# Stick-breaking sums over keys from high and low parts, in one-pass products

### What does this kernel compute?

```python
def stick_breaking(q, k, v):
    for t0 in range(0, s_len, Q_BLOCK):            # Q_BLOCK = 128, s_len = 256
        t1 = t0 + Q_BLOCK
        z = einsum('bhtd,bhsd->bhts', q[:, :, t0:t1], k[:, :, :t1]) * scale
        visible = arange(t1)[None, :] < arange(t0, t1)[:, None]
        log_keep = where(visible, log_sigmoid(-z), 0.0)
        log_between = cumsum(log_keep, axis=3, reverse=True) - log_keep
        w = where(visible, exp(log_sigmoid(z) + log_between), 0.0)
        outs.append(einsum('bhts,bhsd->bhtd', w, v[:, :, :t1]))
```

### What does the change do?

`keep` is split on DVE after the mask: a copy to fp32r gives `keep_hi`, and a subtraction gives `keep_lo`. PE then sums with fp32r products of the two parts. The triangle product runs over all 384 columns of a head at once, for both parts, and the product with ones over the 128 columns of the later keys, for both parts. Triangle and ones are held in fp32r (`after_r`, and one column `one_r` that is read 128 times). Their places come from tiles that are idle in this stage, and the mLSTM row parts `er_parts`, `cm_parts` and `head_rows` move to other tiles; POOL clears them and writes the two fp32r constants.

```diff
-        er_parts, cm_parts, head_rows = wh[:, 0], wh[:, 1], wh[:, 2, 0:ML_H]
+        flat_hi, flat_lo = (w[:].rearrange("p a t -> p (a t)") for w in (wh, wl))
+        er_parts, cm_parts = key_rows[:], flat_hi[:, 0:S]
+        two_heads = lambda t: t.rearrange("p (h n) -> p h n", h=2)
+        keep_hi, keep_lo = two_heads(flat_hi[:, S:4 * S]), two_heads(flat_lo[:, 0:3 * S])
+        after_r, one_r, head_rows = flat_lo[:, 768:896], flat_lo[:, 896:897], flat_lo[:, 900:900 + ML_H]
...
-                    POOL.memset(wh[:, 0:2].bitcast(f32), 0.0).then_inc(sem("ml_rows_cleared"), 1)
+                    POOL.memset(er_parts.bitcast(f32), 0.0)
+                    POOL.memset(cm_parts.bitcast(f32), 0.0).then_inc(sem("ml_rows_cleared"), 1)
...
                     POOL.wait_ge(*after("block2_constants_loaded", 80))
+                    POOL.memset(one_r.bitcast(f32), 1.0)
+                    POOL.tensor_copy(after_r, c2["after"])
...
                     o = ps[:, 4 + hh, :]
-                    mm(o[:, 0:S], c2["after"], keep[:, hh, 0:S], True, False)
-                    mm(o[:, P:S], ones[:], keep[:, hh, S:COLS], False, False)
-                    mm(o[:, S:COLS], c2["after"], keep[:, hh, S:COLS], False, False)
+                    for n, part in enumerate((keep_hi, keep_lo)):
+                        mm(o[:, 0:COLS], after_r, part[:, hh, :], n == 0, False)
+                    for part in (keep_hi, keep_lo):
+                        mm(o[:, P:S], one_r.to_broadcast([P, P]), part[:, hh, S:COLS], False, False)
...
                 V.after()
-                DVE.tensor_tensor(diag, diag, c2["sb_keep"]...,
-                                  ALU.mult).then_inc(sem("sb_keep_made"), 1)
+                V(DVE.tensor_tensor(diag, diag, c2["sb_keep"]...,
+                                    ALU.mult))
+                V.after()
+                V(DVE.tensor_copy(keep_hi, keep))
+                V.after()
+                DVE.tensor_tensor(keep_lo, keep, keep_hi.bitcast(f32), ALU.subtract).then_inc(sem("sb_keep_made"), 1)
```

More of the change, by code:

```diff
@@ L2162, in sb_keep @@
                 V.after()
-                DVE.tensor_tensor(diag, diag, c2["sb_keep"].unsqueeze(1).unsqueeze(1).to_broadcast([P, 2, 2, P]),
-                                  ALU.mult).then_inc(sem("sb_keep_made"), 1)
+                V(DVE.tensor_tensor(diag, diag, c2["sb_keep"].unsqueeze(1).unsqueeze(1).to_broadcast([P, 2, 2, P]),
+                                    ALU.mult))
[3 more added lines that the diff above has]
+                DVE.tensor_tensor(keep_lo, keep, keep_hi.bitcast(f32), ALU.subtract).then_inc(sem("sb_keep_made"), 1)
             def sb_argument(g):
```

### What does the profiler show before the change?

One profiled execution on the slowest core, in us unless ns is written; L12 is line 12 of the kernel. 1 busy time (PEld: TensorE's weight loads), 2 busy tenths in 40 slices (PEclk: granted clock), 3 DMA queues, 4 the chain that ended last, 5 costly groups with the idle time before them and its releaser, 6 DMA issues.

```text
span 1283.7 us, 17155 instructions
## 1 busy us (share of the span) xinstructions
PE 1272.9 (99%) x7018; PEld 1079.0 (84%) x7018; DVE 987.0 (77%) x1274; ACT 648.0 (50%) x621; POOL 105.6 (8%) x141
## 2 busy tenths in 40 slices
PE   9999999999999999999999999999999999999998
PEld 6878888888789888988888888888888888888887
DVE  6657789889877885699989899997576666666663
ACT  6555563444455555455565555655554444444441
POOL 0101200000030100000000010101120000000000
PEclk9999999999999999999999999999999999999999
DMA  9525389996453153567777689899998777777860
GB/s 379 188 79 197 122 313 418 383 369 225 178 214 132 66 206 139 165 209 246 236 230 238 229 263 290 289 313 293 340 361 325 290 289 286 289 286 291 291 231 33
DMA packets 113726, 318.30 MB, mean 248 GB/s; under 512 B 7280, under 2 KB 74096, under 8 KB 92016
## 3 DMA queue, kind: packets, MB, share of 16 engines
q1 hardware_dynamic: 94944, 247.98, 54.3%
q0 software_dynamic: 18416, 68.17, 14.8%
q10 hardware_dynamic: 288, 1.05, 0.2%
HBM read 282.56 MB, written 34.61 MB: 247 GB/s over the span
## 4 chain that ended last, share of the span: by engine, by line
PE 93%; DVE 4%; ACT 2%; issue 0%; POOL 0%; DVEq 0%; ACTq 0%
PE psum L528 91%; PE psum L531 2%; DVE slab_lo L1726 1%; ACT arena L1416 1%; DVE arena L2039 0%; ACT slab_hi L1277 0%; ACT arena L1318 0%; ACT arena L1300 0%; DVE arena L2003 0%; DVE residual L2495 0%; POOL statistics L475 0%; DVE arena L2493 0%; DVE statistics L1947 0%; DVE arena L2049 0%; DVE columns L2019 0%
## 5 line engine op out<-in xcount | busy, mean ns | idle before, releaser
L1726 DVE TENSOR_TENSOR slab_lo<-slab_raw,slab_hi 128x2048 fp32r<-128x2048 f32 x206 | 469.5, 2287 | 177.2 <-ACT slab_hi L1277 177.2
L1277 ACT ACTIVATE slab_hi<-slab_raw 128x2048 fp32r<-128x2048 f32 x206 | 392.8, 1912 | 230.4 <-PE psum L528 226.2
L528 PE MATMUL psum<-slab_hi,x_parts 128*128 128x512 f32 x1520 | 480.6, 392 | 1.8 <-ACT x_parts L1324 0.9
L528 PE MATMUL psum<-x_parts,slab_hi 128*128 128x512 f32 (+1 forms) x1344 | 418.9, 370 | 0.0
L528 PEld LDWEIGHTS psum<-slab_hi,x_parts 128*128 128x128 f32 x1520 | 285.4, 188 | 64.1 <-issue 4.5
L528 PE MATMUL psum<-x_parts,slab_lo 128*128 128x256 f32 x1184 | 329.8, 279 | 0.0
L528 PE MATMUL psum<-slab_lo,x_parts 128*128 128x512 f32 x760 | 295.9, 389 | 0.0
L528 PEld LDWEIGHTS psum<-x_parts,slab_hi 128*128 128x128 f32 x1344 | 241.8, 188 | 44.8 <-DVE arena L2137 0.2
L528 PEld LDWEIGHTS psum<-x_parts,slab_lo 128*128 128x128 f32 x1184 | 223.2, 189 | 0.0
L528 PEld LDWEIGHTS psum<-slab_lo,x_parts 128*128 128x128 f32 x760 | 142.8, 188 | 28.7 <-issue 0.2
L528 PE MATMUL psum<-slab_hi,weighted_hi 128*128 128x512 f32 x296 | 115.9, 392 | 0.1
(11 more groups left out here) (288 smaller groups left out, 1035.5 us busy)
## 6 DMA issues: line engine op xcount, KB each, us to landing
slab_raw<-in_ex_u SPq DMA_DIRECT2D x128, 512.0 KB, 5.5
slab_raw<-in_ex_v SPq DMA_DIRECT2D x64, 1024.0 KB, 5.7
arena<-in_w_ada SPq DMA_DIRECT2D x24, 1024.0 KB, 7.0
slab_raw<-in_w_gu SPq DMA_DIRECT2D x22, 1024.0 KB, 7.2
slab_raw<-in_w_in SPq DMA_DIRECT2D x21, 1024.0 KB, 8.3
hidden_store<-arena POOLq DMA_DIRECT2D x32, 512.0 KB, 6.0
arena<-hidden_store POOLq DMA_DIRECT2D x32, 512.0 KB, 5.3
arena<-gates_store POOLq DMA_DIRECT2D x32, 512.0 KB, 6.5
```

The lines of the kernel that those rows point to most:

```text
L528: return PE.matmul(out, lhsT, rhs, start=start, stop=stop)
L1277: ACTE.activation(slab_hi[:, slot, :], raw[:, slot, :], ACT.Copy).then_inc(hi_made[slot], 1)
L1726: DVE.tensor_tensor(slab_lo[:, slot, :], raw[:, slot, :], slab_hi[:, slot, :].bitcast(f32), ALU.subtract).then_inc(lo_made[slot], 1)
```

### What were the times without the change?

| | us |
|---|---|
| median of 3 runs | 1285.18 (1284.82 to 1285.27) |
| profiled execution | 1285.03 |
| its span | 1283.7 |
| PE busy | 1272.9 (99%) |
| DVE busy | 987.0 (77%) |
| ACT busy | 648.0 (50%) |
| POOL busy | 105.6 (8%) |

### What was predicted before the run?

At the last group DVE's argument, not PE, sets outputs(3): 3 x 1.58 - 0.64 - 0.68 - 0.35 = 3.05, rounded on the way 3.07 us. Added to 1285.03 us: 1288.10; with 0.15 for the median, 1288.2 us; range 1286.0 to 1290.0.

### Did it help?

Run time stayed within half a per cent, up by 0.24%.

The changed kernel takes 1288.54 us (median of 11 runs, 1287.86 to 1289.62) beside 1285.50 us for the kernel before on the same chip (11 runs, 1284.82 to 1286.07): ratio 1.0024 [1.0016, 1.0031], 3.0 us more. The forecast was 1288.2 us. The profiled execution's span is 1286.9 us, before 1283.7 us, with the granted clock at 1.00 in both.

A forecast was written before the change was run, and what follows sets the result against it.

The forecast's parts named there:

- Prices: Stick-breaking stage, per group: PE saves 0.64 us with fp32r products, DVE gains 1.58 us of work from copy and subtraction.
- The rival of the slow copy: DVE's copy to fp32r takes 0.92 us instead of 0.55, giving 4.2 us more, 1289.4 us; chance 0.12.
- What was priced at nothing on POOL: POOL's second memset, one-column memset and 128x128 copy ahead of the stage, claimed hidden by POOL's idleness.
- Group 0: At keep(0), DVE's added 1.58 us cost nothing, since the long wait of 4.0 us for PE lies behind it.
- The slack: DVE's lead over PE: 0.68 us at argument(1), 0.35 at argument(2), none at argument(3), which comes 3.07 us late.
- The new wait at the sums: PE at sums(2) must wait for DVE's copies of outputs(1), a new 1.5 us stall; sums(3) stall too.
- The other sign: Rival: DVE's additions hide in its waits and PE's saving comes through, -2.56 us, 1282.6 us; chance 0.07.
- Half given back: Rival: a later wait shrinks or slack remains, so 0.8 to 2.3 us remain, 1286.7 us; chance 0.17.

The follow-up runs named there:

- experiment 9: Changed kernel with the subtraction for keep_lo done three times in group 0 alone; 1289.05 us, ratio 1.0029 to the kernel before.
- experiment 8: Changed kernel with the subtraction for keep_lo done three times in group 3 alone; 1290.48 us, ratio 1.0041 to the kernel before.
- experiment 10: Kernel before with only the convolution's first taps moved from DVE to ACT; 1284.33 us, ratio 0.9994.
- experiment 2: Changed kernel without DVE's copy and subtraction, both fp32r products reading the high part (sums about doubled); 1283.58 us, ratio 0.9992 to the kernel before.
- experiment 1: Changed kernel with DVE's split kept but PE back on its six fp32 products; 1288.37 us, ratio 1.0025 to the kernel before.
- experiment 7: Changed kernel with one dummy 512-column fp32 PE product ahead of the waits of sums(3) and of outputs(3); 1288.05 us, ratio 1.0022 to the kernel before.
- experiment 4: Changed kernel with convolve((4,)) moved behind argument(3) and the next low part; 1288.77 us, ratio 1.0023 to the kernel before.
- experiment 5: Changed kernel with the convolution's first tap (eight multiplications) moved from DVE to ACT; 1288.04 us, ratio 1.0019 to the kernel before.
- experiment 3: Changed kernel with the whole split, copy and subtraction, moved from DVE to POOL; 1290.26 us, ratio 1.0036 to the kernel before.
- experiment 6: Changed kernel with first taps on ACT and a dummy 512-column PE product ahead of the waits of sums(3) and outputs(3); 1286.53 us, ratio 1.001.

### Why was the prediction right?

**Prices.** Eight fp32r products a group: 1.12 us forecast, 1.10 measured; the saving 0.64 and 0.66. The copy 0.55 and 0.56, the subtraction 0.95 and 0.96, from mask to next work 2.18 and 2.19. The rival of the slow copy (0.92 us) is gone with the row of line 2174. What was priced at nothing on POOL stands at 353 to 356 us, ahead of the stage, and adds 0.4 us to its busy time.

**Group 0.** Forecast as free. Argument(0) still waits 1.77 us, and experiment 9 put another 1.9 us there for 0.09.

**The slack.** Argument(1) should be 0.26, argument(2) 1.49, argument(3) 3.07 us late. From the anchor argument(2) starts at 427.25 - 387.49 = 39.76 us, before it was 425.13 - 386.89 = 38.24: 1.52 late. For argument(1) it is 28.40 against 28.13, 0.27 late. Argument(3) is 51.50 against 48.39, 3.11 late. Experiments 8, 9 and 10 price the same 1.9 us of DVE three times: 1.97 in group 3, 0.09 in group 0, and 0.39 where the slack was still there.

**The new wait at the sums.** 1.5 us at sums(2), for the copies of outputs(1). The products wait 1.5 us there and the weight loads 1.63, and the like stands at sums(3). That it adds nothing beyond DVE's lateness is borne out by outputs(3) being late by DVE's sum alone, and by the chain of waits, which stays on DVE there.

**The other sign.** The busy shares of the profile's page spoke for it, and so did the Trainium skill's rule on the engine with the highest occupancy (page "Perfetto Trace Analysis", Identifying the Most-Contended Engine). Experiment 2 gives it its best case: even with the additions at nothing the stage gains 1.66 us, where the prediction had 1.63 as the most, and not 2.56. PE is at 99% in all these kernels, while 1.9 us of DVE's time, at 77%, moved outputs(3) by 0.1, 0.4 or 2.0 us. The trace disagrees with the rule for this stage.

**Half given back.** It didn't come. From outputs(3) to the end of the span it is 846.03 us against 846.54. The prediction called itself wrong if that distance differed by over 0.5 us, and by the letter 0.51 us is over it. But nothing is given back where a wait could have shrunk: PE's transposes come 4.29 us after outputs(3) in both kernels, and a group of PE's weight loads that waits 0.4 us for DVE 47.89 us after them before (485.05 us) and 47.88 now (488.75 us). The difference arises later, and in experiments 1, 2 and 7, whose code behind outputs(3) is the changed kernel's, the distance is 846.24, 846.07 and 846.72 us, with no order by how late outputs(3) were. So I read it as scatter, and the bound of 0.5 us as set too tight.

**Outside the forecast.** The prediction's sum ran to outputs(3) and took the clock as 1.00 behind it. In the changed kernel's profile that was so, and experiment 7 leaves a few tenths of its median to the clock. That it stayed up there was in part luck: experiment 9's profile has the same waits of PE and lost 1.58 us. In experiments 4 and 5 the same omission made part of the miss: they came 2.2 and 1.7 us above the first expectation, of which their profiles give 1.56 and 1.58 us to the clock. I had counted PE's stalls as harmless when something else was late anyway.

### What carries over to other kernels?

Before moving work from one engine to another, list for every hand-over between the two how early the giver is; work added ahead of a hand-over costs its full time beyond the slack there (0.3 to 0.7 us in this kernel), and again at each hand-over behind it, while the saving on the other side counted once. Where two engines alternate, put the added steps behind work that nobody waits for yet, or inside a wait that is there (group 0's 1.8 us, POOL's power in norm_pair), before giving the change up. And look at the granted clock behind any new stall of TensorE: a kernel can lose part of the gain there, and here one useless product in each of two waits brought it back.

### What did the runs show of the hardware?

**TensorE's clock can fall behind stalls of under 2 us.** In the profile of experiment 5 it fell to 0.50 (1.2 GHz) behind stalls of 1.75 us (at 432.56) and 1.66 us (at 438.21); in experiment 4 behind 1.76 us (at 433.86), 1.42 us (at 443.44) and 0.55 us; in experiment 9 behind 1.77 us (at 433.89) and 2.05 us (at 439.92); in experiment 3 behind one of 1.91 us (at 425.22). In experiment 8 it fell behind a longer one, 3.74 us (at 436.58). The changed kernel's profile has the stalls of experiment 9, 1.77 and 2.04 us, as far apart, and stays at 1.00. So whether the clock falls isn't set by these stalls alone, and these runs don't say what decides. What it costs depends on who is waited for: 1.56 to 1.58 us in experiments 4, 5 and 9, where PE's work was the path, and nothing in the stage in experiments 3 and 8, where PE was waited for by nobody. A product in each of two stalls kept it at 1.00 in experiment 6 and took 1.5 us off experiment 5's median.

**VectorE and GpSimd hold each other up.** In experiment 3 the instruction that began first kept its time, and the other, begun up to 0.24 us later, ended only behind it. POOL's casts of 128x768 that began 0.11 to 0.15 us after DVE's subtraction of 128x2048 took 2.83 to 2.87 us and ended 0.69 to 0.70 us after it; the subtraction kept its 2.28 to 2.29 us. The cast that began 0.08 us before a DVE product of 128x256 took 0.82 us, and the product 1.02 in place of 0.43. Behind POOL's subtractions (1.85 and 1.88 us) a DVE step of 128x255 took 2.04 us in place of 0.5 and a product of 128x256 1.93 in place of 0.43, each ending 0.29 us after POOL. DVE's copies out of PSUM kept their 0.48 us beside the cast (at 411.04 us). POOL's times are rough, and this is one trace. The Trainium skill's page "GPSIMD Engine Reference" (Specifications) says that the two share their SBUF interfaces and that there is contention with VectorE's instructions where they have two SBUF inputs or run in a mode that uses two ports; the trace agrees, and the loss was a factor of 3.5 for the cast and 4 for the single step.

**The pace of fp32r products.** Of 384 columns 0.18 us start to start (403.32 to 403.50 us), of 128 columns 0.11 us by the starts of the weight loads (403.68, 403.79 and 403.90 us); the middle of the 256- and 512-column rows (0.173) was near enough.
